# Latent attention with keys and values made per head, and the output projection between the heads

### What is the reference?

```python
def _mla(x, w_in, g_q, g_kv, w_uq, w_uk, w_uv, w_o, pos):
    h = x @ w_in                                       # 1024 -> 384 + 256 + 64
    c_q = _rmsnorm(h[..., :384], g_q)
    c_kv = _rmsnorm(h[..., 384:640], g_kv)
    k_r = _rope(h[..., 640:], pos)
    q = jnp.einsum('bsr,rhd->bshd', c_q, w_uq)         # 8 heads of 128 + 64
    q_n, q_r = q[..., :128], _rope(q[..., 128:], pos)
    q_lat = jnp.einsum('bshn,chn->bshc', q_n, w_uk)    # 256 per head
    s = (q_lat . c_kv + q_r . k_r) * 192 ** -0.5       # per head, causal
    p = jax.nn.softmax(s, axis=-1)
    o_lat = p @ c_kv                                   # 256 per head
    o = jnp.einsum('bshc,chv->bshv', o_lat, w_uv)      # 128 per head
    return o @ w_o

def memory_branch(q, mem, mem_g, w_kv, q_g, k_g):
    mk, mv = jnp.split(rms_norm(mem, mem_g) @ w_kv, 2, axis=-1)
    kh = rms_norm(split_heads(mk), k_g)                # q likewise; softmax(qh kh) @ mv
```

### Which lines change?

- Keys (`k`) and values are made per head from the latent vectors. Per head the scores take one product of 128 features and one of the rope where they took two and one, the output takes one product where it took two, and the value projection per head is gone. The values are one sum over two slots in `acc`, copied to `rest`.
- The output projection's slots (`w`) stand between the heads' steps, and the heads' scores come in pairs (`s`).
- The rope's turned copies are made by ScalarE, 32 partitions at a time, instead of by products with swapped weights: 6 input chunks instead of 7, and 12 query results instead of 16.
- The norm of the queries by token is taken into the softmax's scale, that of the memory into later scales. The memory's squares are summed by ScalarE from a copy by token (`mem_tok`); `x_tok` is loaded into the same buffer after it.
- TensorE computes 14, 40 and 13 products with zeros in front of the transposes of ln2, rms1 and rms2.

In `MLA_PE`, `r` and `n` are the queries' results, `t` the transposes, `o` the outputs; ScalarE and VectorE have such a list each.

```diff
-STREAM = [("in", 7), ("memk", 4), ("q", 6), ("uk", 2), ("uv", 2), ("wo", 8), ("memva", 2), ("mlp0", 2 * FC), ("memvb", 2),
+STREAM = [("in", 6), ("uk", 2), ("uv", 2), ("memk", 4), ("q", 5), ("wo", 8), ("memva", 2), ("mlp0", 2 * FC), ("memvb", 2),
...
-MLA_STEPS = ([("s", 0), ("t", 2), ("o", 3), ("u", 4)], MLA_H)
+MLA_PE = [("r", 0), ("n", 0), ("r", 1), ("n", 1), ("s", 0), ("n", 2), ("n", 3), ("s", 1), ("t", 0), ("t", 1), ("o", 0), ("o", 1),
+          ("s", 2), ("w", 0), ("t", 2), ("t", 3), ("w", 1), ("o", 2), ("o", 3), ("s", 3), ("t", 4), ("t", 5), ("w", 2), ("o", 4),
+          ("o", 5), ("w", 3), ("t", 6), ("t", 7), ("w", 4), ("o", 6), ("o", 7), ("w", 5), ("w", 6), ("w", 7)]
...
+MLA_TILE = {key: 6 * n for n, key in enumerate(k for k in MLA_PE if k[0] in "rn")}
+MLA_BEGUN = {key: [n for n in range(5) if tile <= 8 * n < tile + 6] for key, tile in MLA_TILE.items()}
...
+            def zero_products(bank, count):
+                for _ in range(count):
+                    mm(bank[:, :], zeros[:, :], mask4(zeros[:, :]), start=True, stop=True)
+            def feature_major(name, idle=0):
 
 
                 n = SCALED[name]
-                open_result((name, 0))
+                zero_products(open_result((name, 0)), idle)
...
+            bank = open_result(("kvstat", 0))
+            pe.wait_ge(sig("in_sq"), 2)
+            for j in range(2):
+                last = mm(bank[:, 0:T], ones, hsq(j), start=j == 0, stop=j == 1)
+            close_result(last, ("kvstat", 0))
+            for j in range(3, 6):
                 chunk("in", j, ("in", j), xh, xl)
...
+            pe.wait_ge(sig("ckv_cut"), 1)
+            for p in range(4):
+                bank = open_result(("k", p))
+                for e in range(2):
+                    for c in range(2):
+                        s, tile = divmod(2 * (2 * p + e) + c, 8)
+                        if tile == 0:
+                            slot_start(SLOT["uk"] + s)
+                        last = cut_product(bank[:, e * T:(e + 1) * T], SLOT["uk"] + s, tile, ckvh[:, c, :], ckvl[:, c, :], c == 0, c == 1, tile == 0)
+                close_result(last, ("k", p))
+            for c in range(2):
+                gather("v", SLOT["uv"] + c, ckvh[:, c, :], ckvl[:, c, :], c == 0, c == 1)
+            bank = open_result(("qstat", 0))
             pe.wait_ge(sig("in_sq"), 5)
...
+            for t in range(2):
+                for j in range(3):
+                    last = mm(bank[:, 32 * t:32 * t + 32], hsq(2 + j)[:, half(t)], C("ones", 1).broadcast_to([P, 32]), start=j == 0, stop=j == 2)
+            close_result(last, ("qstat", 0))
             for j in range(4):
                 chunk("memk", j, ("memk", j), memh, meml, (lambda k: pe.wait_ge(sig("mem_cut"), k // 2 + 1)) if j == 0 else None)
...
+            for kind, n in MLA_PE:
+                key = ("mla", (kind, n))
+                if kind in "rn":
                     bank = open_result(key)
...
-                    for dst, q, keys in ((bank[:, 0:P], 0, P), (bank[:, P:3 * P], P, T)):
-                        for c in range(2):
-                            mm(dst, qlat[:, h, c * T + q:c * T + q + P], ckv[:, c, 0:keys], start=c == 0, stop=False)
-                        last = mm(dst, qr[off, h // 2, q:q + P], kr[off, 0:keys], start=False, stop=True)
+                    for e in range(2):
+                        for k in range(3):
+                            s, tile = divmod(MLA_TILE[(kind, n)] + 3 * e + k, 8)
+                            if tile == 0:
+                                slot_start(SLOT["q"] + s)
+                            last = cut_product(bank[:, e * T:(e + 1) * T], SLOT["q"] + s, tile, cqh[:, k, :], cql[:, k, :], k == 0, k == 2, tile == 0)
                     close_result(last, key)
+                elif kind == "s":
+                    keys = [("mla", ("s", 2 * n + e)) for e in range(2)]
+                    banks = [open_result(k) for k in keys]
+                    wait_drained(pe, ("k", n))
+                    wait_drained(pe, ("mla", ("n", n)))
+                    pe.wait_ge(sig("kr_ready"), 1)
+                    pe.wait_ge(sig("qr_ready"), n // 2 + 1)
+                    for cols_, q, width in ((slice(0, P), 0, P), (slice(P, 3 * P), P, T)):
+                        for e, bank in enumerate(banks):
+                            mm(bank[:, cols_], of_head(qn, 2 * n + e)[:, q:q + P], of_head(kn, 2 * n + e)[:, 0:width], start=True, stop=False)
+                        for e, bank in enumerate(banks):
+                            last = mm(bank[:, cols_], qr[HALVES[e], n, q:q + P], kr[HALVES[e], 0:width], start=False, stop=True)
+                            if q:
+                                close_result(last, keys[e])
                 elif kind == "t":
-                    transposes("mla", h, [(0, 0), (1, 1), (2, 2)])
+                    transposes("mla", n, [(0, 0), (1, 1), (2, 2)])
                 elif kind == "o":
                     bank = open_result(key)
...
-                    for c in range(2):
-                        mm(bank[:, c * T:(c + 1) * T], ckvt[:, 0, half(c)], pT[:, h % 4, 0:T], start=True, stop=False)
-                        last = mm(bank[:, c * T + P:(c + 1) * T], ckvt[:, 1, half(c)], pT[:, h % 4, T:3 * P], start=False, stop=True)
+                    wait_drained(pe, ("mla", ("t", n)))
+                    pe.wait_ge(sig("v_kept"), 4)
+                    mm(bank[:, 0:T], rest[:, 0, n * VD:(n + 1) * VD], pT[:, n % 4, 0:T], start=True, stop=False)
+                    last = mm(bank[:, P:T], rest[:, 1, n * VD:(n + 1) * VD], pT[:, n % 4, T:3 * P], start=False, stop=True)
                     close_result(last, key)
                 else:
...
+                    wait_drained(pe, ("mla", ("o", n)))
+                    gather("wo", SLOT["wo"] + n, oh[:, n, :], ol[:, n, :], n == 0, n == DC - 1)
...
-            feature_major("ln2")
+            feature_major("ln2", 14)
             mlp("mlp1", "ln2")
-            feature_major("rms1")
+            feature_major("rms1", 40)
...
-            feature_major("rms2")
+            feature_major("rms2", 13)
...
+            def turned_parts(dst, bank, width):
+                for first in (0, 64):
+                    for a in range(2):
+                        to, of = slice(first + 32 * a, first + 32 * a + 32), slice(first + 32 - 32 * a, first + 64 - 32 * a)
+                        last = act_fn(dst[to, 0:width], bank[of, 0:width], ACT.Copy)
+                return last
...
+            act.wait_ge(sig("mem_tok_loaded"), 16)
+            for t in range(2):
+                cuts("uv", t)
+                act_fn(x[:, t, :], x[:, t, :], ACT.Square, accum_out=of_tokens("mem_sum")[:, t:t + 1]).then_inc(sig("mem_summed"), 1)
+            act.wait_ge(sig("mem_summed"), 2)
+            act.dma_start(x[:, :, :], x_tok).then_inc(sig("x_tok_loaded"), 16)
...
-                drain(act_fn(vm[:, t, first:first + T], bank[:, 0:T], ACT.Copy), (stage, t))
+                drain(act_fn(vm[:, t, first:first + T], bank[:, 0:T], ACT.Copy, scale=of_tokens("root")[:, t:t + 1]), (stage, t))
...
+            def turned(dst, bank, buffers, ready, n, width, key):
+                straight, crossed = buffers
+                cos, sin = [C(name, T).rearrange("p (a t) -> p a t", a=1).broadcast_to([P, width // T, T]) for name in ("cos", "sin")]
+                dve.wait_ge(sig(ready), n)
+                drain(tt(straight, bank, cos, ALU.mult), key)
+                own.link(tt(crossed, crossed, sin, ALU.mult))
+                return tt(dst, straight, crossed, ALU.add)
+            def memory_low(pair):
+                dve.wait_ge(sig("mem_hi"), pair + 1)
+                for c in (2 * pair, 2 * pair + 1):
+                    last = stt(meml[:, c, :], memc(c), G("mem_g", c), memh[:, c, :].bitcast(F32), ALU.mult, ALU.subtract)
+                last.then_inc(sig("mem_cut"), 1)
...
+                if kind == "r":
+                    key = ("mla", ("r", n))
+                    turned(qr[:, 2 * n:2 * n + 2, :], work[RESULT[key] % 4][:, :].rearrange("p (a t) -> p a t", a=2), (ha[:, :, :], hb[:, :, :]), "q_turned", n + 1, 2 * T, key)\
+                        .then_inc(sig("qr_ready"), 1)
+                elif kind == "n" and n % 2:
+                    bank = wait_filled(dve, ("mla", ("n", n)))
+                    drain(nc.vector.tensor_copy(qn[:, n, :], bank[:, :]), ("mla", ("n", n)))
+                elif kind == "s":
+                    for h in (2 * n, 2 * n + 1):
+                        negative_scores("mla", h, three, (NOPE + ROPE) ** -0.5, (C("causal", P), C("causal", T, P)), of_tokens("large", 1), of_tokens("q_root"))
+                elif kind == "d":
+                    normalise("mla", n, three)
+                elif kind == "o":
+                    key = ("mla", ("o", n))
+                    dve.wait_ge(sig("oh_hi"), n + 1)
+                    drain(minus(ol[:, n, :], work[RESULT[key] % 4][:, 0:T], oh[:, n, :]), key)
```

(186 more changed lines are left out.)

220 lines of the change are left out of this document (72 added, 148 removed).

### Where does the old version spend its time?

How to read it: one execution, slowest core, us unless ns; L and a number is a source line. 1 busy time by engine, 2 the same in 40 slices (tenths; PEclk the granted TensorE clock), 3 DMA queues, 4 the chain that set the end, 5 groups by cost and what they waited for, 6 DMA issues and landing times.

```text
span 1189.1 us, 23311 instructions
## 1 busy us (share of the span) xinstructions
PE 1134.3 (95%) x8776; PEld 1027.1 (86%) x8776; DVE 777.5 (65%) x1308; ACT 648.8 (55%) x1151; POOL 7.1 (1%) x19
## 2 busy tenths in 40 slices
PE   6999999999999979999997989999989998999998
PEld 6988789999988769999977978899879997999997
DVE  4876475555786676555676765452574686877776
ACT  4545465445567665544547844342736546666664
POOL 1000000000000000000000000000000000000000
PEclk9999999999999999999998999899999999999999
DMA  9350556665665326565562432121114654765663
GB/s 345 113 175 25 189 159 184 188 180 191 191 213 200 107 69 212 185 186 183 188 212 79 152 107 91 46 81 55 54 52 127 209 172 133 213 191 181 191 182 104
DMA packets 49254, 181.76 MB, mean 153 GB/s; under 512 B 5488, under 2 KB 5648, under 8 KB 48416
## 3 DMA queue, kind: packets, MB, share of 16 engines
q1 hardware_dynamic: 46800, 169.37, 45.6%
q0 software_dynamic: 1520, 7.56, 1.9%
q10 hardware_dynamic: 864, 3.84, 0.8%
HBM read 179.68 MB, written 1.07 MB: 152 GB/s over the span
## 4 chain that ended last, share of the span: by engine, by line
PE 86%; DVE 8%; ACT 4%; issue 2%; DMA 1%; DVEq 0%; POOL 0%; ACTq 0%; POOLq 0%
PE acc L664 26%; PE work L627 12%; PE work L630 12%; PE work L631 12%; PE acc L627 3%; PE acc L631 3%; PE acc L630 3%; PE work L1113 2%; DVE wlo L1882 2%; ACT whi L1346 1%; PE work L844 1%; PE work L928 1%; PE work L738 1%; PE work L830 1%; PE work L845 1%
## 5 line engine op out<-in xcount | busy, mean ns | idle before, releaser
L1882 DVE TENSOR_TENSOR wlo<-raw,whi 128x1024 fp32r<-128x1024 f32 x321 | 391.8, 1223 | 180.4 <-ACT whi L1346 179.5
L1346 ACT ACTIVATE whi<-raw 128x1024 fp32r<-128x1024 f32 x321 | 338.0, 1057 | 142.0 <-PE acc L664 89.9
L627 PE MATMUL work<-xh,whi 128*128 128x256 f32 x1112 | 317.2, 285 | 4.5 <-DVE xl L1892 3.8
L630 PE MATMUL work<-xl,whi 128*128 128x256 f32 x1112 | 314.5, 283 | 0.0
L631 PE MATMUL work<-xh,wlo 128*128 128x256 f32 x1112 | 313.7, 282 | 0.0
L627 PEld LDWEIGHTS work<-xh,whi 128*128 128x128 f32 x1112 | 211.8, 190 | 14.4 <-issue 6.4
L630 PEld LDWEIGHTS work<-xl,whi 128*128 128x128 f32 x1112 | 211.6, 190 | 3.1
L631 PEld LDWEIGHTS work<-xh,wlo 128*128 128x128 f32 x1112 | 212.2, 191 | 0.0
L664 PE MATMUL acc<-whi,hl 128*128 128x512 f32 x344 | 107.8, 395 | 0.0
L664 PE MATMUL acc<-whi,hh 128*128 128x512 f32 x344 | 107.7, 394 | 0.0
L664 PE MATMUL acc<-wlo,hh 128*128 128x512 f32 x344 | 107.3, 393 | 0.0
(11 more groups left out here) (430 smaller groups left out, 1724.4 us busy)
## 6 DMA issues: line engine op xcount, KB each, us to landing
raw<-weights SPq DMA_DIRECT2D x321, 512.0 KB, 3.6
gb<-ln_rows POOLq DMA_DIRECT2D x4, 1024.0 KB, 6.6
bias<-bias_scratch POOLq DMA_DIRECT2D x1, 2048.0 KB, 12.1
qlat<-mem_t ACTq DMA_DIRECT2D x1, 1024.0 KB, 15.3
x<-x_tok ACTq DMA_DIRECT2D x1, 1024.0 KB, 18.4
out_tok<-res SPq DMA_DIRECT2D x4, 256.0 KB, 2.1
sqr<-x_t ACTq DMA_DIRECT2D x1, 768.0 KB, 9.4
con<-table POOLq DMA_DIRECT2D x1, 608.0 KB, 4.1
```

Of the source, the lines that this page charges most:

```text
L627: a = mm(dst, whi[:, n % RING, col], hi, start=start, stop=False, skip_group_check=shared)
L630: mm(dst, whi[:, n % RING, col], lo, start=False, stop=False, skip_group_check=shared)
L1346: act_fn(whi[:, n % RING, :], raw[:, n % RING, :], ACT.Copy).then_inc(cut_hi, 1)
L1882: tt(wlo[:, n % RING, :], raw[:, n % RING, :], whi[:, n % RING, :].bitcast(F32), ALU.subtract).then_inc(cut_lo, 1)
```

### What were the times without the change?

| what | before |
|---|---|
| median of three runs | 1194.4 us |
| the profiled execution, and its span | 1190.85 us, 1189.1 us |
| TensorE, VectorE, ScalarE busy, share of the span | 95%, 65%, 55% |
| TensorE on the chain that ended last | 86% |
| granted TensorE clock, mean | 0.984 |
| 38.4 to 52.0 us: TensorE busy, granted clock | 11.69 us, 0.87 |
| 110 to 120 us: TensorE busy, granted clock | 8.51 us, 1.00 |
| 120 to 130 us: TensorE busy, granted clock | 9.13 us, 0.83 |
| TensorE waits for the memory's low part | 1.9 us |
| TensorE waits before the transposes of ln2, rms1, rms2 | 3.37, 10.20, 3.23 us |
| granted clock at 436 to 442, 630 to 636, 999 to 1005 us | 1.00, 0.50, 1.00 |

### What was expected?

TensorE was taken to bound the kernel up to the first layer norm: 1194.4 - 23 (net work) - 7 (pauses, clock) + 3 (new waits) - 1.5 (zero products) = 1166 us, between 1157 and 1178 us.

### Faster or slower?

The kernel now needs 2.4% less time.

The changed kernel took 1163.26 us (median of four runs, 1161.7 to 1164.5) beside 1193.81 us for the kernel before: a ratio of 0.9762, 95% interval 0.9739 to 0.9785 (the two medians alone give 0.974, inside it). The forecast was 1166 us, between 1157 and 1178. The profiled execution took 1161.7 us, its span is 1159.9 us.

The account below looks back on a forecast made before the run.

Parts of the forecast that it names:

- A third of each score step's long products goes, by estimate 0.65 us: Attention scores on TensorE: shorter long products save 0.65 us per head, 10 us over eight heads with the output steps.
- the pause after the rope's products comes half as often for a pair: Attention scores on TensorE: the 0.33 us pause after a head's rope products, twice per head, halves; 2 us less.
- 7 us: Attention on TensorE: projection filling 1.5 and 0.9 us pauses, no 1.9 us memory-cut wait, 3.5 us low clock gone.
- 3 us back: Attention keys: they wait for a norm chain and four ScalarE quarter copies while VectorE and ScalarE are nearly full; 3 us lost.
- The wait for the keys' norm chain: Attention keys: a new wait for a norm chain, counted with four quarter copies on ScalarE in 3 us lost.
- the projection between the heads fills pauses: Attention: the output projection between heads can fill pauses of 1.5 and 0.9 us between 110 and 130 us.
- the forecast's strongest way to slower: Attention: four head pairs each wait some 8 us for the softmax chain, ending near 1198 us; chance of slower 0.03.
- The zero products ahead of the first rms norm: Before the first rms norm: they fill a 10.2 us wait, after which the clock stood at 0.50; worth 1.5 us.
- About 0.5 us of smaller sums: First stage on TensorE: smaller sums go along with the memory's sum of squares (3.45 us), saving about 0.5 us.
- Up to the first layer norm TensorE sets the end: First stage: TensorE bounds the time, attention products following without a pause; 23 us net comes off the path.

### Why the forecast held, and which of its steps failed

The main cause is TensorE's own work in the latent attention. Two heads' scores take 2.66 us where one head's took 2.74 us, an output step takes 0.65 us instead of 1.31 us, 108 weight products at 0.12 us apart and a sum of squares of 3.45 us are gone, and 24 products for the values came in at 0.23 us, 5.6 us together. The scores are 8 x 2.74 - 4 x 2.66 = 11.3 us, the outputs 8 x 0.66 = 5.3 us, the weight products 13 us; less 5.6 us the sum is some 27 us. The first stage got 26.7 us shorter, of 29.2 us in the whole span. With the 2 us lost to waits and clock (below), these terms leave some 1.5 us of the stage open; 0.4 us of it is TensorE's first product, which started at 9.48 us instead of 9.84 us, and 0.4 us four transposes of the latent vectors, 0.11 us apart, that are gone too. Two runs support that: 72 query products computed twice pushed the first transposes back by 8.5 us, counting a pause that they shortened, which is 72 x 0.118 us; and the old kernel with 32 products of its value projection left out was 3.5 us faster behind its first scores.

The forecast was 1166 us, and 1163.3 us was measured. But two steps of the sum were wrong, in opposite directions: the scores gave 4 us more than forecast, pauses and clock 6 us less, so that the sum came this near is in part luck.

- "A third of each score step's long products goes, by estimate 0.65 us" per head, and 2 us in all because the pause after the rope's products comes half as often for a pair: the second of these terms was mis-sized. The forecast had 7.2 us for the scores, the traces have 11.3 us. With the scores taken head by head, two heads' products took 4.07 us where the old kernel took 2 x 2.74 us: 0.7 us per head, 5.6 us in all, much as forecast (5.2 us). Taken in pairs they took 2.66 us: 1.4 us more per pair, again 5.6 us, where 2 us were forecast. The pause of 0.33 us that the forecast counted on stands in none of its rows, and the old kernel's timeline has no gap between these products; the forecast left the rope's products at their old price. In the changed kernel the two heads' rope products lie on rows 0 to 63 and 64 to 127 and stand next to each other, and the pair of them takes 0.42 us, as long as one (0.64 us at 256 columns). The Trainium skill says in "TensorE: Matmul & The Clock Gate", section "Part 3: Packing small matmuls — row/col tiling", that products on different row groups run concurrently; the 0.42 us agree with it. In "TensorEngine Tiling (Array Packing)", section "Key Properties", it says that a change of the tiling mode drains the engine. The head-by-head run, in which each 128-feature product stands behind a 64-row product, fits that: beside the 1.0 us of rope products it lost another 0.4 us per pair; that this is the drain was not shown by itself.
- "7 us" of pauses and low clock saved, and "3 us back" for new waits: this step failed, because it did not look at what VectorE had queued ahead of the first softmax. In the old kernel's first stage TensorE's waits were 4.6 us (1.9, 2.3 and 0.4) and the low clock cost 3.5 us (0.87 over 13.6 us, 0.83 over 10 us). In the new one the waits are 5.0 us, and the low clock costs 0.05 x 10 + 0.46 x 10 = 5.1 us (granted clock 0.95 and 0.54 in two windows of 10 us). Instead of 4 us saved, 2 us were lost. The wait for the keys' norm chain was there as forecast (1.8 us), but the largest one was not seen: in VectorE's order two weight cuts and a copy stand ahead of the first heads' normalisation, TensorE paused for 2.51 us, and the clock stood at 0.54 from 80 to 90 us. With the normalisation alone moved ahead of them, the kernel took 1154.96 us, 6.7 us less than the change by the ratios, and the clock there was 1.00.
- That the projection between the heads fills pauses is right in kind. With it moved behind all heads, the kernel was some 3 us slower by the ratios, not clear of their intervals, and the stage 3.8 us longer, with some 1.7 us less lost to the clock there. So the order is worth a little, and the forecast's strongest way to slower (each pair of heads waits 8 us for its softmax, 1198 us) is far from what happened.
- The zero products ahead of the first rms norm: 1.5 us forecast, 1.8 us measured between the last product of the MLP and the first sums behind the norm, and nothing that the total can show: without them the kernel took 1163.27 us. At ln2 and rms2 the forecast was nothing, and it was 0.1 us up to the transposes.
- "About 0.5 us of smaller sums" did not come: six products of 256 columns, 0.216 us apart, are gone, and twelve of 32 columns, 0.11 us apart, came in for them (43.74 to 44.99 us): 1.3 us each.
- "Up to the first layer norm TensorE sets the end" holds for the heads, not for the queries. In the old kernel with 21 of the query products left out (2.5 us) the first scores came 0.2 us earlier, 0.5 us counted from TensorE's first product, because VectorE's work for the rope copies and its weight cuts set the pace there. Alone, those products paid little. In the change the copies went to ScalarE with them, and there the query products do count, as the 72 computed twice showed (8.5 us). How much of the 13 us would have been lost without that move was not tried.

### What carries over to other kernels?

Price a step from its products in the order in which they will stand: here two 64-row products on different halves of the rows, next to each other, cost as much as one (0.42 us), and with each of them apart the whole step cost half as much again (4.07 us for 2.66 us). When work is taken out of the busiest engine, look at what the other engines have queued ahead of the step that it then waits for; here two cuts that were not urgent cost 6.7 us, more than interleaving the output projection gained, through a pause of 2.5 us and the clock behind it. Before counting products as saved, check that the engine that evacuates their results was not the bound; here 2.5 us of products saved 0.5 us alone.

### What did the runs show of the hardware that was not expected?

After the same pause at 77.2 us (2.51 and 2.53 us, same order of work) the clock stayed low for different times. It was 0.95 and 0.54 in the windows 70 to 80 and 80 to 90 us of the changed kernel, and 0.84 and 0.82 in the run without the zero products, whose first stage is the same: 1.7 us of difference between executions of the same instructions. Likewise after a wait of 3.37 us ahead of ln2: in the kernel before the clock was 1.00 behind it (436 to 442 us), in the run without the zeros 0.72 (406 to 412 us).

With the first heads normalised ahead of the cuts, 0.30 and 0.67 us were the longest waits in that place, and the clock did not fall at all; with 72 query products computed twice the wait was 1.44 us, and it fell, to 0.83 in 80 to 90 us.

And the stretch from rms1 to rms2, where the instructions of five runs are the same, took between 361.77 and 367.6 us. The granted clock over it was 0.98 in the three shorter ones and 0.96 in the two longer ones, 0.02 of 365 us, or some 7 us by estimate: enough for the whole spread. Why it fell more often there in two of them was not looked for.
